# Output projection by row tile, with the sample's top rounds between the last tiles, and earlier stores of attention rows

### Which function is being tuned?

```
for l in range(2):
    h = rms_norm(x, norm1_g[l]);  z = h @ w_in[l]
    oa, ob, oc, ox = attention A (dense), B (low rank), C (window), X (memory)
    merged = sum over the four of  sigmoid(z_gate_b) * (o_b @ w_branch_b)
    x = x + merged @ w_out[l]                       # output projection
    h = rms_norm(x, norm2_g[l])
    aff = softmax(h @ w_router[l])                  # 16 experts
    gate, idx = top_k(aff.T, n * 2 // 16)           # 32 of the prompt, 64 of the sample, per expert
    y = (silu(h[idx] @ wg) * (h[idx] @ wu)) @ wd * gate     # per expert
    x = x.at[idx].add(y)
```

### What was edited?

Three orders are written anew. In attention, `store_pair` of the pair that is ready in the middle of a gate goes in front of parts of that gate: in branch A in front of part 0, in branch C in front of part 2 of the middle gate of three. The projection goes tile by tile, the sample's four tiles first (`TILES`), with turn and routing of the last tile between the groups. The affinities of the sample are turned in the middle of group 10, apart from the prompt's, into a bank of their own, and the sample's eight rounds of top 8 are spread over VectorE's last iteration and the tail. Loads 5 to 11 of the first expert's weights go behind all six row stores, the first load of branch weights waits for another semaphore, and the table for the square root is loaded ahead of its use.

```diff
+TILES = (2, 3, 4, 5, 0, 1)
+NSAMPLE = 4
...
                     for i in range(4):
-                        store_gate(l, g, i)
                         if i == 0 and g % 2:
                             store_pair(l, g - 1)
+                        store_gate(l, g, i)
...
-                    if c % 3 == 2:
-                        store_pair(l, 8 + c // 3 * 2)
                     for i in range(4):
+                        if c % 3 == 1 and i == 2:
+                            store_pair(l, 8 + c // 3 * 2)
                         store_gate(l, 8 + c, i)
...
-                load_branch(0, fg_mm, 4 * NGATE - 1)
+                load_branch(0, lo_made, NGEMM - 1)
...
-                    if t == 3:
-                        sp.wait_ge(out_mm.sem, out_mm.at(l, 11))
-                        ex = l * NE
-                        for pos in range(EARLY, MSLOTS):
-                            load_m(ex, pos)
+                sp.wait_ge(out_mm.sem, out_mm.at(l, 11))
+                for pos in range(EARLY, MSLOTS):
+                    load_m(l * NE, pos)
...
-                    if t + 2 < NT:
-                        mean_square(t + 2)
                     act.wait_ge(rl_max.sem, rl_max.at(l, t))
                     act.activation(lg[:, t, :], bank[6][:, 0:NE], ACT.Exp, bias=rst[:, t, 0:1],
                                    accum_out=rst[:, t, 1:2]).then_inc(rl_exp.sem, 1)
+                    if t + 1 < NT:
+                        act.preload_act_table(ACT.Sqrt)
+                        mean_square(t + 1)
...
-                for g in range(NT):
-                    residual(g)
-                for i in range(NT + 3):
-                    if i < NT:
-                        residual(NT + i)
-                    if 1 <= i <= NT:
-                        norm2(i - 1)
-                    if i >= 3:
-                        affinity(i - 3)
...
+                for i in range(NT):
+                    if i >= 1:
                         norm2(i - 1)
+                    if i == NSAMPLE + 1:
+                        affinities_in(1)
+                        best8(1, 0)
+                    residual(2 * i)
+                    if i == NSAMPLE + 1:
+                        for r in range(1, 4):
+                            best8(1, r)
+                    if i >= 1:
+                        affinity(i - 1)
+                    residual(2 * i + 1)
+                best8(1, 4)
+                norm2(NT - 1)
+                for r in range(5, 7):
+                    best8(1, r)
+                affinity(NT - 1)
+                best8(1, 7)
+                affinities_in(0)
+                for r in range(CAPS[0] // 8):
+                    best8(0, r)
...
-                for g in range(NT):
-                    project(g)
-                for i in range(NT + 3):
-                    if i < NT:
-                        project(NT + i)
-                    if i >= 3:
-                        route(i - 3)
-                    if 2 <= i < NT + 2:
-                        turn_h(i - 2)
...
+                for i in range(NT):
+                    project(2 * i, 0, 4)
+                    if i == NSAMPLE + 1:
+                        turn_affinities(1)
+                    project(2 * i, 4, KD)
+                    if i >= 1:
+                        turn_h(i - 1)
+                    project(2 * i + 1, 0, 4)
+                    if i >= 1:
+                        route(i - 1)
+                    project(2 * i + 1, 4, KD)
+                turn_h(NT - 1)
+                route(NT - 1)
+                turn_affinities(0)
```

More of the change, by code:

```diff
@@ L446, in build @@
         rl_aff = sig("rl_aff", 6)
-        aff_t = sig("aff_t", 1)
+        aff_t = sig("aff_t", 2)
         top_done = sig("top_done", 1)
@@ L690, in m_loads @@
                         load_m(ex, pos)
[L692 to L694 removed]
+                for i, t in enumerate(TILES):
+                    sp.wait_ge(r2_normed.sem, r2_normed.at(l, i))
                     sp.dma_start(x_acc[t * P:(t + 1) * P, :], X2[:, t, :]).then_inc(x_out.sem, 16)
[L696 to L701 removed]
+                    sp.dma_start(h_rows[t * P:(t + 1) * P, :], H2[:, i % 2, :]).then_inc(h_out[i % 2].sem, 16)
+                sp.wait_ge(out_mm.sem, out_mm.at(l, 11))
+                for pos in range(EARLY, MSLOTS):
+                    load_m(l * NE, pos)
                 with sp.Fori(0, NE - 1) as e:
@@ L1500, in norm2 @@
                     dve.drain()
[L1502 to L1505, removed]
+                    dve.wait_ge(r2_turn.sem, r2_turn.at(l, 2 * (i - 2) + 1))
+                    if i >= 2:
+                        dve.wait_ge(h_out[i % 2].sem, h_out[i % 2].at(l, i // 2 - 1))
@@ L1506, in norm2, with affinity @@
+                    dve.scalar_tensor_tensor(out=H2[:, i % 2, :], in0=X2[:, TILES[i], :], scalar=row_rt[:, i % 2:i % 2 + 1],
                                              in1=g_n2[:], op0=ALU.mult, op1=ALU.mult).then_inc(r2_normed.sem, 1)
[L1508 to L1512, removed]
-                    dve.drain()
-                    dve.tensor_scalar(lg[:, t, :], lg[:, t, :], rst[:, t, 2:3], None, ALU.mult).then_inc(rl_aff.sem, 1)
+                def affinity(i):
+                    dve.wait_ge(rl_mm.sem, rl_mm.at(l, i))
+                    dve.tensor_reduce(rst[:, i, 0:1], bank[6][:, 0:NE], AX.X, ALU.max, negate=True).then_inc(rl_max.sem, 1)
+                    dve.wait_ge(rl_exp.sem, rl_exp.at(l, i))
+                    dve.reciprocal(rst[:, i, 2:3], rst[:, i, 1:2])
+                    dve.drain()
+                    dve.tensor_scalar(lg[:, i, :], lg[:, i, :], rst[:, i, 2:3], None, ALU.mult).then_inc(rl_aff.sem, 1)
@@ new lines, in affinities_in, with best8 @@
+                def affinities_in(s):
+                    t0, n = SEQS[s]
+                    dve.wait_ge(aff_t.sem, aff_t.at(l, 1 - s))
+                    dve.tensor_copy(affT[:, t0 * P:(t0 + n) * P], bank[6 + s][0:NE, 512 - n * P:512])
+                    dve.drain()
+                def best8(s, r):
+                    t0, n = SEQS[s]
+                    a = affT[:, t0 * P:(t0 + n) * P]
+                    c = s * CAPS[0] + 8 * r
+                    v = val[:, c:c + 8]
+                    dve.max(v, a)
+                    dve.drain()
+                    dve.max_index(idu[:, c:c + 8], v, a)
+                    if r + 1 < CAPS[s] // 8:
+                        dve.match_replace(a, v, a, -1.0)
+                    dve.drain()
@@ L1867, in route, with turn_affinities @@
                     ins.then_inc(rl_mm.sem, 1)
-                pe.wait_ge(g2_in.sem, g2_in.at(l, 1))
-                for g in range(NT):
-                    project(g)
-                for i in range(NT + 3):
-                    if i < NT:
-                        project(NT + i)
-                    if i >= 3:
-                        route(i - 3)
-                    if 2 <= i < NT + 2:
-                        turn_h(i - 2)
-                pe.wait_ge(rl_aff.sem, rl_aff.at(l, NT - 1))
-                pe.sem_inc(passed["pe"], 1)
-                for t in range(NT):
-                    b, c = (bank[6], t) if t < 2 else (bank[7], t - 2)
-                    ins = pe.transpose(b[0:NE, c * P:(c + 1) * P], lg[:, t, :], ident[:])
-                ins.then_inc(aff_t.sem, 1)
+                def turn_affinities(s):
+                    i0, n = (NSAMPLE, NT - NSAMPLE) if s == 0 else (0, NSAMPLE)
+                    pe.wait_ge(rl_aff.sem, rl_aff.at(l, i0 + n - 1))
+                    pe.sem_inc(passed["pe"], 1)
+                    for i in range(n):
+                        c = 512 - (n - i) * P
+                        ins = pe.transpose(bank[6 + s][0:NE, c:c + P], lg[:, i0 + i, :], ident[:])
+                    ins.then_inc(aff_t.sem, 1)
+                pe.wait_ge(g2_in.sem, g2_in.at(l, 1))
+                for i in range(NT):
[12 more added lines that the diff above has]
+                turn_affinities(0)
                 pe.wait_ge(top_done.sem, top_done.at(l, 0))
```

66 lines of the change are left out of this document (26 added, 40 removed).

### What did one profiled run look like?

How to read it: one execution, slowest core, us unless ns; L and a number is a source line. 1 busy time by engine, 2 the same in 40 slices (tenths; PEclk the granted TensorE clock), 3 DMA queues, 4 the chain that set the end, 5 groups by cost and what they waited for, 6 DMA issues and landing times.

```text
span 3588.0 us, 46589 instructions
## 1 busy us (share of the span) xinstructions
PE 3279.6 (91%) x16644; PEld 2417.4 (67%) x16644; DVE 1918.0 (53%) x2596; ACT 1808.3 (50%) x2875; POOL 380.4 (11%) x476
## 2 busy tenths in 40 slices
PE   4999999889999599999969999999999995999997
PEld 4976777677554477776669677777765554777765
DVE  3443343553242588888734433345523317888886
ACT  3346445544211477777643554444432124777775
POOL 0011001111000021111100110111110000111111
PEclk9999999999999699999979999999999997999999
DMA  5112111122622599999842121112126335999997
GB/s 198 50 42 71 46 59 37 51 70 96 224 91 102 195 366 371 370 376 370 308 157 61 54 66 44 43 42 67 57 92 237 109 117 213 364 372 374 370 376 276
DMA packets 340507, 626.43 MB, mean 175 GB/s; under 512 B 16768, under 2 KB 102784, under 8 KB 340256
## 3 DMA queue, kind: packets, MB, share of 16 engines
q1 hardware_dynamic: 332880, 595.19, 46.5%
q0 software_dynamic: 7472, 29.17, 3.3%
HBM read 564.54 MB, written 66.06 MB: 176 GB/s over the span
## 4 chain that ended last, share of the span: by engine, by line
PE 75%; DVE 6%; SPq 5%; ACT 5%; DMA 5%; issue 2%; DVEq 1%; POOL 1%; ACTq 0%; POOLq 0%
PE bank L1655 12%; PE bank L1595 11%; PE bank L1597 11%; PE bank L1596 11%; PE bank L1837 8%; PE bank L1848 5%; PE bank L1712 4%; SPq L678 4%; PE bank L1687 3%; PE bank L1679 3%; DMA mraw<-in_w_down_dram 2%; PE bank L1794 1%; PE bank L1707 1%; PE bank L1796 1%; DMA o_rows<-OS 1%
## 5 line engine op out<-in xcount | busy, mean ns | idle before, releaser
L1155 DVE TENSOR_TENSOR mlo<-mraw,whi 128x2048 fp32r<-128x2048 f32 x192 | 439.5, 2290 | 97.6 <-ACT whi L817 97.6
L1155 DVE TENSOR_TENSOR mlo<-mraw,wlo 128x2048 fp32r<-128x2048 f32 x192 | 439.3, 2289 | 49.9 <-ACT wlo L817 47.1
L1596 PE MATMUL bank<-mlo,xsT_hi 128*96 128x512 f32 x1024 | 403.3, 394 | 0.0
L817 ACT ACTIVATE wlo<-mraw 128x2048 fp32r<-128x2048 f32 x192 | 367.3, 1913 | 60.7 <-PE bank L1597 36.8
L817 ACT ACTIVATE whi<-mraw 128x2048 fp32r<-128x2048 f32 x192 | 366.9, 1912 | 52.4 <-PE bank L1597 34.5
L1655 PE MATMUL bank<-hT_lo,whi 128*128 128x512 f32 (+1 forms) x1024 | 383.6, 375 | 0.0
L1655 PE MATMUL bank<-hT_hi,whi 128*128 128x512 f32 (+1 forms) x1024 | 359.3, 351 | 12.0 <-ACT fgs L812 12.0
L733 POOL TENSOR_SCALAR PR<-PR,prec 128x256 f32<-128x256 f32 (+2 forms) x336 | 194.9, 582 | 1613.4 <-DVE prec L1387 1613.4
L1655 PE MATMUL bank<-hT_hi,wlo 128*128 128x512 f32 (+1 forms) x1024 | 351.3, 343 | 0.0
L1356 DVE TENSOR_REDUCE nmax<-bank 128x1 f32<-128x512 f32 (+1 forms) x240 | 135.0, 564 | 391.2 <-PE bank L1679 270.2
L1595 PE MATMUL bank<-whi,hT_hi 128*128 128x256 f32 (+1 forms) x1088 | 312.3, 287 | 6.8 <-issue 6.8
(11 more groups left out here) (230 smaller groups left out, 6325.9 us busy)
## 6 DMA issues: line engine op xcount, KB each, us to landing
mraw<-in_w_gate_up_dram SPq DMA_DIRECT2D x256, 1024.0 KB, 14.2
mraw<-in_w_down_dram SPq DMA_DIRECT2D x128, 1024.0 KB, 15.7
wraw<-in_w_in_dram SPq DMA_DIRECT2D x50, 1024.0 KB, 5.9
G<-g_cols SPq DMA_DIRECT2D x16, 1536.0 KB, 6.5
g_cols<-fgs SPq DMA_DIRECT2D x64, 256.0 KB, 2.0
wdir<-in_w_branch_dram SPq DMA_DIRECT2D x8, 1792.0 KB, 11.2
o_rows<-OS SPq DMA_DIRECT2D x24, 384.0 KB, 2.8
oT<-o_rows SPq DMA_DIRECT2D x2, 4608.0 KB, 15.1
```

Source lines behind the costliest of these rows:

```text
L817: act.activation(m_hi(pos), m_raw(pos), ACT.Copy).then_inc(hi_made.sem, 1)
L1155: dve.tensor_tensor(m_lo(pos), m_raw(pos), m_hi(pos), ALU.subtract)\
L1596: pe.matmul(out, lhs_hi, rhs_lo, start=False, stop=False)
```

### What were the times without the change?

| | |
|---|---|
| timed runs | median 3584.16 us of 3, from 3582.19 to 3588.68 |
| the profiled execution | 3589.76 us, its span 3588.0 us |
| TensorE matmul busy | 3279.6 us, 91% |
| VectorE, ScalarE busy | 1918.0 us (53%), 1808.3 us (50%) |
| the chain that ended last | PE 75%, DVE 6%, SPq 5%, ACT 5%, DMA 5% |

### What happened to the run time?

Change in run time: -1.7%.

The changed kernel took 3521.49 us (median of 4 runs, 3520.56 to 3522.84), the kernel before, on the same chip, 3583.18. The ratio is 0.9826, 95% interval 0.9809 to 0.9843: 61.7 us less, where 58.6 were forecast. The profiled execution took 3521.88 us.

A forecast was written before the change was run, and what follows sets the result against it. Bounds: branch C's attention waiting on late OS stores, and the output projection with its serial tail. 26.0 + 2 + 30.6 = 58.6 us off the 3584.16 median gives 3525.6 us, range 3506 to 3552.

The forecast's parts named there:

- Stores in branch C: Pair's store moved between gate parts: TensorE's idle time, 19.1 us, and the slow-clock stretches behind it, 6.9, go; 26.0 us.
- Stores in branch A: Pair's store passes one gate part; 2 us saved, between 0 and 7.
- Projection: Output projection by tile and its tail: 15.3 us a layer gained after the gather's extra cost, 30.6 in two.
- residual 11 on time: VectorE's last iteration: rounds 1 to 3 fit beside a group, turn and routing, with less than a microsecond to spare.
- last turn and routing at half clock: Tail after the projection: TensorE, idle over 4 us, runs these at half clock; 7.5 us from turn to affinities' transposes.
- The gather: First gather of a layer starts while loads 5 to 11 still flow; 3 us extra, between 0 and 5.2.
- the rule of queues taking turns: Alternative estimate for the first gather: engines alternate queues packet by packet, so 1 us extra and the time 4 us lower.
- The rounds are hidden: Against the rival that rounds 0 to 3 push residual 11 in VectorE's last iteration: 17 us lost, 3543; 7%.
- no other wait came in branch C: Against the rival that another wait replaces the store's in branch C: 26 us lost, 3552; 7%.
- the experts are not longer: Against the rival that the experts' load stream gives the projection's gain back: 30.6 us lost, 3556; 6%.
- The slower rival: TensorE's clock falls to half during the projection, costing 96 us a layer, 192 in all: 3718; 3%.
- The first load of the branch weights: It waits for the last split of gate weights; put at nothing, as the store in front covers it.

The follow-up runs named there:

- late_loads: The changed kernel with the last four of the seven loads (weight blocks 8 to 11) sent only once the first gather has landed; 3515.87 us.
- warm_turn: The changed kernel with four matmuls that nobody reads on TensorE between the last projection group and the last turn; 3519.39 us.
- loads_first: The changed kernel with all seven loads of weight blocks 5 to 11 sent ahead of the last tile's two stores; 3524.40 us.
- low_first: late_loads with the last norm ahead of round 4 and two expert weight blocks' low parts ahead of the gathered rows' low parts; 3518.95 us.
- low_after_issue: late_loads plus early norm, three unread matmuls before the last turn, and two weight blocks' low parts behind a GpSimd signal after the gather; 3511.90 us.

### Why was the prediction right?

**Stores in branch C: 26.0 forecast, 27.1 in the traces.** From the second to the last copy into OS of an iteration the traces have 42.24, 43.59, 42.31 and 44.98 us before, 36.39, 36.65, 36.37 and 36.63 now, 27.1 us less. Of it 19.1 are the four idle stretches. The other 8.0, where 6.9 were put down for the clock, are TensorE's own time: over these windows its matmuls, equal in number, were busy for 146.7 us before and 138.6 now, at a mean granted clock of 0.92 to 0.96 then and 1.00 now. The forecast took 1.7 us from one place for all four; by iteration it was 1.7, 2.6, 1.7 and 2.0. No run held the clock up with the idle time left in, so that the clock alone makes up this rest was not tried by itself. The second of the four windows, before and after (columns as in the earlier trace rows):

```profile
812.45:856.04 43.59, 37.40 (x228) 32.49 (x228) 16.03 (x52) 16.82 (x49) 5.25 (x10) 0.92 0.19 61
```

```profile
805.54:842.19 36.65, 34.78 (x228) 30.10 (x228) 16.05 (x52) 16.81 (x49) 5.21 (x10) 1.00 0.22 73
```

**Stores in branch A: 2 forecast, 3.3 measured** (0.41, 0.38, 0.40 and 2.11 in its four iterations, by the same copies), within 0 to 7. The run of the stores alone has 30.6 us for both, the sum of the two is 30.4.

**Projection: 30.6 forecast, 31.4 in the profiles** (148.23 and 147.74 less 131.96 and 132.58), 34.3 in the median of its own run. With the stores' 30.4 this makes 61.8 us, where the medians have 61.7. The steps held one by one: 96.4 us long for 96.1; granted clock 1.00; no turn waits for H2 but the last; residual 11 on time, with 1.16 us to spare where "less than a microsecond" was forecast; round 4 makes the norm 0.6 us late; last turn and routing at half clock; from the projection's end to the first expert matmul 35.5 us, for 34 to 38.

**The gather: 3 us a layer forecast.** It took 7.20 and 8.03 us, 2.8 and 4.0 above the 4.39 and 4.04 that it took alone, and late_loads shows the cause: with 4 MB held back it takes 4.2 us again, and the layers are 3.0 and 3.4 us shorter. The size came out, but in part by luck: it was three quarters of 3.9 us, since only three of the gather's four microseconds alone were to lie beside the loads, and these were still at 379 GB/s from 1191 to 1192 and flowing until about 1194.5, so nearly all of its 7.20 us lay beside them. By the rule of queues taking turns (the Trainium skill, DMA: Bandwidth & Descriptors, Queues, rings and completion order) it would have been 1 us, as the estimate of the prediction has it; the runs show about three times that. That a gather need not wait for the whole train does hold here: in warm_turn it landed at 1187.12, and the loads flowed at 375 GB/s or more until 1189. loads_first shows that the other order is no way out: the rows then wait for the loads.

**What the rivals got.** The rounds are hidden, no other wait came in branch C (in its four iterations TensorE waits for nothing longer than 0.8 us), the experts are not longer (1608.4 and 577.8 us, where before had 1628.8, with the attention of layer two in it, and 580.0), and the clock held in the projection. The slower rival stood beside what the Trainium skill (TensorE: Matmul & The Clock Gate, Part 4: PE-mode transpose) says of transposes, that they do not count as work for the clock as matmuls do; with a turn of 0.87 us and a routing of 1.69 us between the matmuls of every tile the granted clock stayed at 1.00 for 80 us, so that remark does not carry over to this mixture; a stretch of turns alone was not run. The first load of the branch weights, put at nothing, was not tried by itself: TensorE's wait for these weights is 12.7 us in all, 13.1 before.

### What carries over to other kernels?

A transfer that stands behind others in one queue's program may be late because of when it is issued, not of how long it takes: look at the issue time first, and move the issue into a gap where the queue has nothing to send. In a serial tail, count what runs beside each piece: here hiding eight rounds gave 24.3 us in the profiles, while later shaves at one engine (clock, norm, low parts) gave each no more than the slack of the engine next to it. And a big prefetch sent just ahead of a small urgent transfer made that transfer 1.6 and 2.0 times as long here; holding back what is not needed yet gives it back.

### What did the runs show of the hardware that was not expected?

GpSimd's instructions waited for VectorE's. The copy of 96 numbers took 0.18 us alone and 1.95 beside a subtraction of two SBUF tiles; the gather instruction 1.01 us alone and 2.13 or 2.99 beside them. The ends fit a block by whole instructions: one subtraction takes 2.25 us (half of 4.50), so the first in low_first ends at 1185.72, and GpSimd's copy at 1185.81; the second ends at 1187.97, and the gather instruction, which came during it, at 1188.85; in low_after_issue the first ends at 1187.33, and the gather instruction at 1188.27, in both cases about its own microsecond later. VectorE was not held up in turn: its two subtractions take 4.49 us in low_after_issue, where GpSimd's instruction ends inside the second. The Trainium skill (SBUF — State Buffer, SBUF: two separate sides) says that VectorE and GpSimd share a pair of ports as an exclusive lock, held for a whole instruction, and that a VectorE operation with two SBUF inputs takes it against a GpSimd operation that reads SBUF. The trace agrees by these ends on GpSimd's side, as far as its spans in a profile go, which are rough; it does not show VectorE blocked. The rows' turn, 2.1 us late in low_after_issue, is TensorE's own, so the delay itself does not hang on these spans.

A GpSimd signal placed behind the gather instruction was acted on by VectorE 0.19 us before that instruction's start in the profile (0.17 us in layer two), as far as these rough spans go. Here the signal's place in the program did not mean that the instruction ahead of it had done its work.
